# A hybrid decoder step: when sums leave PSUM in the projections, and the order of the opening

## What was changed

In the projections and in the output projection, `from_psum` of product n now comes before `hi` and `lo` of product n + 2, on ScalarE and on VectorE. In the opening, the FFN convolution's bias and taps are loaded by GpSimd's queue instead of ScalarE's, and turned together with the contexts, after the second fold; the context copies stand inside `quarter(0)`; the first adaLN row leaves PSUM before the root is awaited; the first two `lo` come after `quarter(0)`; a small Sqrt early on ScalarE brings the table load forward.

```diff
@@ -585,6 +585,8 @@
                            state_ffn_conv[0].rearrange("b r (g x) -> (b r g) x", g=8)).then_inc(in_ctx, 16)
             pool.dma_start(srow[0:96].rearrange("p c f -> p (c f)"),
                            state_conv[0].rearrange("b r (g x) -> (b r g) x", g=4)).then_inc(in_ctx, 16)
+            pool.dma_start(vrow[0:2 * FC, 2, :], ffn_conv_b[0].rearrange("(c p) -> c p", p=P)).then_inc(in_ctx, 16)
+            pool.dma_start(vrow[0:2 * FC, 3:6, :], ffn_conv_w[0].rearrange("k (c p) -> c k p", p=P)).then_inc(in_ctx, 16)
             for dst, src in ((dtb, dt_bias), (nega, a_log), (dskip, d_skip)):
                 pool.dma_start(dst[:], src.rearrange("o h -> h o")).then_inc(in_misc, 16)
             pool.dma_start(sbb[:], sb_bias.to_broadcast([P, HA])).then_inc(in_misc, 16)
@@ -808,11 +810,11 @@
                     c0 = (g * 4 + m) * P
                     i = tr(ps[:, bank, m * P:(m + 1) * P], xrow[:, t, c0:c0 + P], P)
                 i.then_inc(x_T, 1)
-            pe.wait_ge(in_vec, 16 * 10)
-            pe.wait_ge(x_out, 3)
-            for n in range(6):
-                k = P if n == 0 else (2 * KC + (KCONV + 1) * XC + SC if n == 1 else 2 * FC)
-                i = tr(ps[:, 2 + n // 4, (n % 4) * P:(n % 4) * P + k], vrow[0:k, n, :], k)
+            pe.wait_ge(in_vec, 16 * 8)
+            pe.wait_ge(x_out, 2)
+            for n in range(2):
+                k = P if n == 0 else 2 * KC + (KCONV + 1) * XC + SC
+                i = tr(ps[:, 2, n * P:n * P + k], vrow[0:k, n, :], k)
             i.then_inc(rows_T, 1)
             pe.wait_ge(rows_out, 5)
             for i in range(2):
@@ -827,22 +829,21 @@
                 ada()
             pe.wait_ge(rows_out, 6)
             mm(ps[:, 0, 0:T], ones[:], rT[:], start=True, stop=True).then_inc(sum_ready, 1)
-            for i in range(2):
-                ada()
-            pe.wait_ge(rows_out, 7)
-            pe.wait_ge(in_ctx, 32)
-            pe.wait_ge(x_out, 4)
-            for n in range(11):
-                i = tr(ps[:, 1 + n // 4, (n % 4) * P:(n % 4 + 1) * P], frow[:, n, :], P)
-            i.then_inc(rows_T, 1)
-            for n in range(3):
-                i = tr(ps[:, 4, n * 96:(n + 1) * 96], srow[0:96, n, :], 96)
-            i.then_inc(rows_T, 1)
-            for i in range(2):
+            for i in range(4):
                 ada()
             fold()
-            pe.wait_ge(rows_out, 8)
+            pe.wait_ge(rows_out, 7)
+            pe.wait_ge(in_ctx, 64)
+            pe.wait_ge(x_out, 4)
             pe.wait_ge(root_ready, 1)
+            pe.wait_ge(mod_ready, 2)
+            for n in range(3):
+                i = tr(ps[:, 3, n * 96:(n + 1) * 96], srow[0:96, n, :], 96)
+            for n in range(4):
+                i = tr(ps[:, 4, n * P:n * P + 2 * FC], vrow[0:2 * FC, 2 + n, :], 2 * FC)
+            for n in range(11):
+                i = tr(ps[:, (5, 6, 1)[n // 4], (n % 4) * P:(n % 4 + 1) * P], frow[:, n, :], P)
+            i.then_inc(rows_T, 1)
 
             for kind in MIXER:
                 if kind == "a":
@@ -850,6 +851,8 @@
                 else:
                     if pos.g % PROJ_GROUPS == 0:
                         pe.wait_ge(h_lo, pos.g // PROJ_GROUPS + 1)
+                    if pos.g == 0:
+                        pe.wait_ge(rows_out, 8)
                     product(lambda k: (hhi[:, k // QC % 2, k % QC, :], hlo[:, k // QC % 2, k % QC, :]))
             fold()
 
@@ -1277,14 +1280,14 @@
                 act.dma_start(xrow[:, t, :], x_prompt[0, t * P:(t + 1) * P]).then_inc(in_x, 16)
             act.dma_start(xrow[0:TS, NT, :], x_sample.rearrange("b t d -> (b t) d")).then_inc(in_x, 16)
             for n, r0, src in ((0, 0, b_ada), (0, MODC, g_pre_mix), (0, MODC + KC, g_post_mix), (1, 0, g_pre_ffn),
-                               (1, KC, g_post_ffn), (1, V_CB, conv_b), (1, V_GS, g_ssd_norm), (2, 0, ffn_conv_b)):
+                               (1, KC, g_post_ffn), (1, V_CB, conv_b), (1, V_GS, g_ssd_norm)):
                 k = src.shape[1] // P
                 act.dma_start(vrow[r0:r0 + k, n, :], src[0].rearrange("(c p) -> c p", p=P)).then_inc(in_vec, 16)
             act.dma_start(vrow[V_CW:V_CB, 1, :], conv_w[0].rearrange("k (c p) -> (k c) p", p=P)).then_inc(in_vec, 16)
-            act.dma_start(vrow[0:2 * FC, 3:6, :], ffn_conv_w[0].rearrange("k (c p) -> c k p", p=P)).then_inc(in_vec, 16)
             act.wait_ge(c_T, 1)
-            act.wait_ge(consts, 1)
+            act.wait_ge(consts, 3)
             fn(cs[:, 0:KC * NSEQ], ps[:, 1, 256:256 + KC * NSEQ], ACT.Silu).then_inc(c_ready, 1)
+            fn(rtok[:, NT + 1:], eps[:], ACT.Sqrt)
             norms = [0]
 
             def square(dst, src, ready=lambda p: None, parts=range(4)):
@@ -1361,11 +1364,11 @@
                     a += 1
                 else:
                     q, g = product_of(n)
-                    if n + 2 < QUARTERS * PROJ_GROUPS:
-                        hi()
                     if q == 0:
                         for i in range(2):
                             from_psum(proj[:, MC * g + 2 * i:MC * g + 2 * i + 2, :], n, i)
+                    if n + 2 < QUARTERS * PROJ_GROUPS:
+                        hi()
                     n += 1
 
 
@@ -1498,11 +1501,11 @@
             hi()
             for n in range(QUARTERS * PROJ_GROUPS, QUARTERS * (PROJ_GROUPS + OUT_GROUPS)):
                 q, g = product_of(n)
-                if n + 2 < QUARTERS * (PROJ_GROUPS + OUT_GROUPS):
-                    hi()
                 if q == 2:
                     for i in range(2):
                         from_psum(mT[:, MC * g + 2 * i:MC * g + 2 * i + 2, :], n, i)
+                if n + 2 < QUARTERS * (PROJ_GROUPS + OUT_GROUPS):
+                    hi()
                 if q == 1 and g:
                     act.wait_ge(*evacuated(2 * n - 1))
                     square(sq2, mT, parts=(g - 1,))
@@ -1621,23 +1624,19 @@
 
             def vectors():
                 dve.wait_ge(rows_T, 1)
-                for n, k in ((0, P), (1, V_GS + SC)):
-                    cp(vecT[:, n, 0:k], ps[:, 2, n * P:n * P + k])
-                cp(vecT[:, 2:4, 0:2 * FC], ps[:, 2, 2 * P:4 * P].rearrange("p (v k) -> p v k", v=2)[:, :, 0:2 * FC])
-                cp(vecT[:, 4:6, 0:2 * FC], ps[:, 3, 0:2 * P].rearrange("p (v k) -> p v k", v=2)[:, :, 0:2 * FC])\
-                    .then_inc(rows_out, 1)
+                cp(vecT[:, 0, :], ps[:, 2, 0:P])
+                cp(vecT[:, 1, 0:V_GS + SC], ps[:, 2, P:P + V_GS + SC]).then_inc(rows_out, 1)
 
             def contexts():
-                dve.wait_ge(rows_T, 3)
+                dve.wait_ge(rows_T, 2)
                 rows = ctxT[:].rearrange("p (g c) r -> p c r g", c=11)
-                for n in range(3):
-                    k = min(4, 11 - 4 * n)
-                    cp(rows[:, 4 * n:4 * n + k], ps[:, 1 + n, 0:k * P].rearrange("p (c r g) -> p c r g", c=k, g=8))
+                cp(rows[:, 8:11], ps[:, 1, 0:3 * P].rearrange("p (c r g) -> p c r g", c=3, g=8))
                 for g in range(4):
-                    i = cp(xpad[:, 3 * g:3 * g + 3, :, 0:KCONV - 1],
-                           ps[:, 4, 0:288].rearrange("p (c b k g) -> p g c b k", c=3, b=NB, g=4)[:, g])
-                i.then_inc(rows_out, 1)
-
+                    cp(xpad[:, 3 * g:3 * g + 3, :, 0:KCONV - 1],
+                       ps[:, 3, 0:288].rearrange("p (c b k g) -> p g c b k", c=3, b=NB, g=4)[:, g])
+                cp(vecT[:, 2:6, 0:2 * FC], ps[:, 4, :].rearrange("p (v k) -> p v k", v=4)[:, :, 0:2 * FC])
+                cp(rows[:, 0:4], ps[:, 5, :].rearrange("p (c r g) -> p c r g", c=4, g=8))
+                cp(rows[:, 4:8], ps[:, 6, :].rearrange("p (c r g) -> p c r g", c=4, g=8)).then_inc(rows_out, 1)
 
             def lo():
 
@@ -1680,7 +1679,7 @@
             def per_seq(m, chunks=KC):
                 return m[:, :, 1:NSEQ].unsqueeze(3).to_broadcast([P, chunks, NB, LS])
 
-            def quarter(p):
+            def quarter(p, meanwhile=lambda: None):
 
 
                 part = slice(4 * p, 4 * p + 4)
@@ -1695,6 +1694,7 @@
                 dve.wait_ge(xr_ready, p + 1)
                 c.link(tt(smp(hf), smp(hf), per_seq(gainT[:, part], QC), MUL))
                 tt(smp(hf), smp(hf), per_seq(modT[:, SH1 + 4 * p:SH1 + 4 * p + 4, :], QC), ADD).then_inc(hs_ready, 1)
+                meanwhile()
                 dve.wait_ge(h_hi, p + 1)
                 if p >= 2:
                     dve.wait_ge(w_used, ring.gemm[PROJ_GROUPS * (p - 1) - 1] + 1)
@@ -1757,17 +1757,16 @@
             cp(rT[:], ps[:, 5, 0:T]).then_inc(rows_out, 1)
             vectors()
             dve.wait_ge(rows_out, 7)
+            rows_of()
             norms[0] += 1
             dve.wait_ge(root_ready, norms[0])
             c.link(dve.reciprocal(rT[:], rT[:]))
+            mod_of()
             rows_of()
-            contexts()
             mod_of()
+            quarter(0, contexts)
             lo()
             lo()
-            rows_of()
-            mod_of()
```

(5 more changed lines are left out.)

## The computation

```python
mod = jax.nn.silu(c) @ lw['w_ada'] + lw['b_ada']          # 2048 x 12288
sh1, sc1, g1, sh2, sc2, g2 = jnp.split(mod[:, None, :], 6, axis=-1)
h = rmsnorm(x, lw['g_pre_mix']) * (1 + sc1) + sh1
m, ... = mixer(h, lw, conv_ctx, ssm_h0, k_past, v_past)   # proj = h @ w_in ; ... ; out = [y, o] @ w_out
x = x + g1 * rmsnorm(m, lw['g_post_mix'])
h = rmsnorm(x, lw['g_pre_ffn']) * (1 + sc2) + sh2
f, ffn_new = conv_ffn(h, lw, ffn_ctx)                     # w_ffn_in, causal conv with ffn_conv_w, w_ffn_out
x = x + g2 * rmsnorm(f, lw['g_post_ffn'])
```

## Where the time went without the edit

| what | value |
|---|---|
| time, median of 3 runs (lowest to highest) | 2064.57 us (2064.29 to 2068.29) |
| the profiled execution: its time, its span | 2064.84 us, 2062.6 us |
| busy TensorE, VectorE, ScalarE | 1799.7, 1018.3, 661.3 us |
| mean granted TensorE clock | 0.904 of full speed |
| first product of the projections starts, last adaLN unit of the stage ends | 60.90 us, 526.84 us |
| stretch 406 to 436 us: TensorE busy, granted clock, DMA | 25.81 us, 0.90, 245 GB/s |
| output projection, 1040 to 1180 us: product matmuls waiting for VectorE's adds | 7.6 us in 5 waits |
| projections, 75 to 525 us: TensorE before L709 (the dt products) | 14.5 us idle in 3 waits |

### Its profile

One profiled execution on the slowest core, in us unless ns is written; L12 is line 12 of the kernel. 1 busy time (PEld: TensorE's weight loads), 2 busy tenths in 40 slices (PEclk: granted clock), 3 DMA queues, 4 the chain that ended last, 5 costly groups with the idle time before them and its releaser, 6 DMA issues.

```text
span 2062.6 us, 32013 instructions
## 1 busy us (share of the span) xinstructions
PE 1799.7 (87%) x13877; PEld 1600.4 (78%) x13877; DVE 1018.3 (49%) x1344; ACT 661.3 (32%) x646; POOL 56.0 (3%) x151
## 2 busy tenths in 40 slices
PE   4888978789756887798699699999999999999997
PEld 3766867678544665565488499999999999999997
DVE  2233434333466332353444565665665665665666
ACT  2333112121452433211322254333333333333335
POOL 2000000000000000001000000000000000000000
PEclk9898988898777898558799899999999999999999
DMA  9576676677417898105577244544554544444441
GB/s 346 200 256 230 224 265 216 216 262 249 148 52 231 314 383 278 31 1 179 207 262 245 97 132 157 168 167 166 167 167 166 164 164 164 164 164 164 164 164 62
DMA packets 183355, 389.50 MB, mean 189 GB/s; under 512 B 7609, under 2 KB 16393, under 8 KB 182919
## 3 DMA queue, kind: packets, MB, share of 16 engines
q1 hardware_dynamic: 179488, 375.68, 52.9%
q0 software_dynamic: 2656, 9.06, 1.2%
q10 hardware_dynamic: 1072, 2.73, 0.4%
HBM read 377.03 MB, written 10.41 MB: 188 GB/s over the span
## 4 chain that ended last, share of the span: by engine, by line
PE 71%; DMA 9%; DVE 8%; ACT 5%; issue 5%; SPq 0%; ACTq 0%; DVEq 0%
PE ps L767 13%; PE ps L766 13%; PE ps L765 13%; DMA raw<-in_w_in_dram 6%; PE ps L746 4%; PE ps L726 4%; PE ps L747 4%; PE ps L748 4%; PE ps L687 4%; PE ps L942 2%; DMA raw<-in_w_out_dram 1%; PE ps L698 1%; ACT whi_in L1332 1%; PE ps L1082 1%; PE ps L1073 1%
## 5 line engine op out<-in xcount | busy, mean ns | idle before, releaser
L1647 DVE TENSOR_TENSOR wlo<-raw,whi 128x2048 fp32r<-128x2048 f32 x145 | 330.7, 2288 | 246.7 <-ACT whi L1332 245.1
L765 PE MATMUL ps<-h2hi,whi 128*128 128x288 f32 x1408 | 417.2, 296 | 12.3 <-DVE wlo L1647 12.3
L767 PE MATMUL ps<-h2hi,wlo 128*128 128x288 f32 x1408 | 420.4, 299 | 0.0
L766 PE MATMUL ps<-h2lo,whi 128*128 128x288 f32 x1408 | 416.9, 296 | 0.0
L1332 ACT ACTIVATE whi<-raw 128x2048 fp32r<-128x2048 f32 x144 | 275.6, 1915 | 440.3 <-PE ps L767 372.2
L765 PEld LDWEIGHTS ps<-h2hi,whi 128*128 128x128 f32 x1408 | 265.5, 189 | 12.9 <-issue 11.9
L746 PE MATMUL ps<-hhi,whi_in 128*128 128x288 f32 x704 | 221.5, 315 | 57.7 <-DVE proj L1739 47.0
L766 PEld LDWEIGHTS ps<-h2lo,whi 128*128 128x128 f32 x1408 | 266.8, 190 | 0.0
L767 PEld LDWEIGHTS ps<-h2hi,wlo 128*128 128x128 f32 x1408 | 265.4, 188 | 0.0
L747 PE MATMUL ps<-hlo,whi_in 128*128 128x288 f32 x704 | 218.4, 310 | 0.0
L748 PE MATMUL ps<-hhi,wlo 128*128 128x288 f32 x704 | 217.6, 309 | 0.0
(11 more groups left out here) (426 smaller groups left out, 2466.7 us busy)
## 6 DMA issues: line engine op xcount, KB each, us to landing
raw<-in_w_ffn_in_dram SPq DMA_DIRECT2D x88, 1024.0 KB, 5.0
raw<-in_w_ada_dram SPq DMA_DIRECT2D x85, 1024.0 KB, 8.5
raw<-in_w_in_dram SPq DMA_DIRECT2D x44, 1024.0 KB, 5.3
raw<-in_w_ffn_out_dram SPq DMA_DIRECT2D x44, 1024.0 KB, 5.0
kring<-in_cache_k_dram SPq DMA_DIRECT2D x64, 512.0 KB, 5.6
vring<-in_cache_v_dram SPq DMA_DIRECT2D x64, 512.0 KB, 5.6
raw<-in_w_out_dram SPq DMA_DIRECT2D x13, 1024.0 KB, 7.5
araw<-in_w_ada_dram SPq DMA_DIRECT2D x8, 1024.0 KB, 19.1
```

The source lines that it names most:

```text
L765: mm(o, high[:, q, cols], xh, start=(first and q == 0), stop=False)
L766: mm(o, high[:, q, cols], xl, start=False, stop=False)
L767: i = mm(o, low[:, q, cols], xh, start=False, stop=(last and q == QC - 1))
L1647: tt(low_of(u), landed_at(u), high_of(g).bitcast(F32), SUB).then_inc(lo_ready, 1)
```

## Timing with the edit

The kernel now needs 4.2% less time.

The changed kernel takes 1975.88 us (median of 4 runs, 1973.18 to 1989.18) against 2064.95 us for the kernel before (now 4 runs): a ratio of 0.9578, 95% interval 0.9534 to 0.9623. A second sample, taken with the experiments, gave 1979.21 against 2062.86 us, 0.9601 (0.9553 to 0.9649). The profiled execution took 1973.18 us, its span is 1970.7 us.

The account below looks back on a forecast made before the run. TensorE was taken to bound the projections, though held up by waits for VectorE's adds. Gains of 68 us there, 7 us in the opening and 6 us in the output projection made 81 us: 1984 us forecast, range 1966 to 2010.

Parts of the forecast that it names:

- The main cause: Projections: TensorE waits 47.0 us in all for VectorE's ready adds, which stand behind the split of a later unit.
- Which adds cost: Projections: a period's third product stops half way for a unit that TensorE does not need until four adaLN units later.
- Loads as the next bound: Projections: 7 MB of loads per period take about 19 us, below TensorE's 24 to 25 us, so loads should not bound.
- The sum for the projections: Projections: 47 us of VectorE waits, 4 behind ScalarE, about 25 of half-speed steps, less about 8, leaving 68 us.
- the forecast had taken off 8: Projections: about 8 us deducted because three preparations of the next quarter start behind a split ending near the period's end.
- steps at half clock: Projections: after each of eleven long waits some 16 steps run at 0.24 us, not about 0.13; about 25 us together.
- The term for ScalarE: Projections, first quarter: 4 us of TensorE's waits behind ScalarE, of the same kind as those for VectorE's adds, would go.
- The opening: Before the first product: 7 us gained from tap waits, context copies and splits; loads and one split still precede it.
- The output projection: Output projection: 7.6 us of TensorE's waits for VectorE's adds should go nearly whole, counted as 6 us.
- The slower side: Projections: late splits cost 2 to 3 us in some 30 product waits, old waits become load waits; about 2075 us.

## Afterwards

### Why the prediction was right, and which terms were off

The forecast was 1984 us, from 81 us of gain. 1975.88 us was measured, 89 us of gain; a second sample of both kernels gave 84 us (1979.21 against 2062.86 us).

**The main cause was named, and it is shown.** VectorE works through its instructions in order, and an add whose sums were ready stood behind the split of a unit that had not landed, so TensorE waited for PSUM. With only VectorE's two lines moved, and the opening, ScalarE and the output projection as before, the projections fell from 455.3 to 387.3 us and the kernel to 0.9700 of its time. The Trainium skill (PSUM — Partial Sum Buffer, section Engine vs sequencer instructions) calls the queues of ScalarE and VectorE strict FIFO; the trace agrees, with VectorE idle for 10.13 us ahead of the split while two adds followed it at once.

**Which adds cost.** The forecast said that a period's third product stops for the first unit of the next one. The runs confirm this and sharpen it. With VectorE's old order put back only after the middle product of each period, the projections were 43.5 us longer than in the changed kernel and nine waits returned. With the old order put back after all other products, they were 21.3 us longer, with just two waits of 8 us, both at a quarter's end, where the period has two products and the unit two behind the first of them lies behind the adaLN units. Splits inside a period, also ahead of their adds, cost next to nothing.

**Loads as the next bound.** The forecast held that loads would not become the bound of the projections: 19 us of loads in a period of 24 to 25. A full period came out at 23.66 us with TensorE busy throughout, at 312 GB/s, where it had been 30.70 us at 240 GB/s. From 75 us on, no product of the projections waits for its load or split any more. A late split still costs TensorE time in one place, the preparation of the next quarter of h.

**The sum for the projections.** 68 us were forecast, 67.7 measured. TensorE's idle time fell by the 47.0 us of waits for VectorE's adds and the 3.9 us of waits for ScalarE's copies. It rose by 9.2 us, from 14.5 to 23.7, before the dt products at the three preparations of a quarter, where the forecast had taken off 8. That leaves 41.7 us. For steps at half clock the forecast had counted about 25 us. TensorE's busy time, for the same instructions, fell from 389.9 to 363.7 us, 26.1 us, and the mean granted clock of the stage rose from 0.90 to 0.96. The steps of about 0.24 us inside products became 27 in place of 216, which is 20 us of this; where the other 6 lie was not separated. Of the 9.2 us, 5.6 came at the second and third preparation: VectorE has two splits to do before it prepares h (in one of the two they start at 174.62 and 178.16 us), and the first of them waits for its load. The other 3.7 us came at the first preparation.

The Trainium skill (TensorE: Matmul & The Clock Gate, section What's actually happening) has a throttled state of 1.2 GHz and a busy one of 2.4; the trace agrees, with steps of 0.24 us at a granted clock of 0.50 after the 4.38 us wait, and of 0.133 us at 1.00 in an undisturbed stretch.

**The term for ScalarE failed.** I counted 4 us for the two waits behind ScalarE's copies in the first quarter. The waits went, but the quarter is no shorter for it: from the first product to the first of the second quarter it took 102.8 to 105.6 us in four profiles with ScalarE's old order and 103.7 to 104.1 us in four with the new one. What went there, 3.9 us, came back as 3.7 us at the first preparation: TensorE's wait before it is 4.8 to 5.0 us in the four profiles with the old order and 8.7 us in all four with the new one. In the changed kernel ScalarE's `hi` of the second unit ahead of that preparation starts at 123.22 us, right behind a copy out of PSUM that had waited for TensorE until 122.67 us; its `lo` follows at 125.16 us, and only then the preparation. With ScalarE's old order everywhere the projections still took 387.3 us. So ScalarE's order was worth nothing measurable there.

**The opening.** 7 us were forecast, and the first product started 7.5 us earlier (at 53.4 to 55.3 us in five profiles with the new opening, at 60.9 to 62.7 us in three with the old one). The reason given holds in the main: the context copies no longer stand ahead of the first product, and loads and one split still do. The 2.50 us for which TensorE had waited for the FFN taps are gone, but in the changed kernel it waits twice 1.65 us for adaLN weights soon after. The parts of the new opening were not measured one by one, so how the 7.5 us divide among them stays open. With the new opening alone the kernel took 2055.82 us against 2059.08, 3.3 us between medians, interval 0.8 to 8.6.

**The output projection was sized too small.** I took 6 us, less than its 7.6 us of waits for VectorE's adds. It became 9.6 us shorter, and 9.4 when it alone was changed. All the 7.6 us went; in all TensorE's idle time in this stretch fell by 8.0 us, from 29.0 to 21.0, and its busy time by 1.6, from 145.5 to 143.9, which the forecast had left out.

**What the sum did not hold.** The touched stretches lost 84.8 us, 4 more than forecast, mostly the output projection. The remaining 4 us to the first median are within its interval (78 to 96 us by 0.9623 and 0.9534), and the second sample's 84 us leaves nothing over. The attention stretch, whose instructions are unchanged, was 13.9 us shorter in the first pair of profiles and the FFN, unchanged too, 6.8 us longer; a second profile of the very same changed program put the attention at 490.7 instead of 483.0 us and the FFN at 874.6 instead of 881.8 us, so neither is counted as the change's.

**The slower side did not come.** The forecast's slow case, 2075 us, had the old waits turn into waits for loads or late splits. Of that kind only the 9.2 us at the preparations of a quarter appeared.

### What to carry to other kernels

On an engine that works in order, put what frees a buffer for the engine that sets the time ahead of what prepares work two units further on: the second waits for a load, and everything behind it waits too. Ask of each wait whose data it needs; the costly ones here were those whose unit lay behind four units of other work. Such a wait is worth more than its length when TensorE's clock falls in it: 4.38 us became 7.04. And ask where the time goes next: the 3.9 us of waits for ScalarE's copies came back as 3.7 us before the next preparation.

### What was not expected of the hardware

The same program does not repeat stage by stage. In the attention stretch the two profiles of the changed kernel took 483.0 and 490.7 us with a mean granted clock of 0.79 and 0.76. In the FFN, whose instructions are the same in every kernel here, the mean granted clock was 0.99 in all eight profiles, and still there are two speeds. In five profiles the mean step from matmul to matmul is 133.3 to 133.4 ns and the stretch takes 874.6 to 875.8 us; in three it is 134.3 to 134.4 ns and 881.0 to 881.8 us. The changed kernel is in both groups, so it is not the program that sets this 1%; what does is open. A gain below 10 us is therefore read from its own stretch, not from the span.
